# Three weight buffers and six gather rows in place of four and five, in an encoder block with a product-key expert layer

## What was changed

The weight ring has three buffers instead of four. The dense stage's ring, which is those buffers and the two halves of `kv`, has five instead of six. The U and V rings have six buffers instead of five. The bytes of on-chip memory are the same: 8 KB per partition go from one to the other.

```diff
-NRING = 6
+NRING = 5
...
-NW = 4
-NU = 5
-NV = 5
+NW = 3
+NU = 6
+NV = 6
```

## The computation

```python
def reference(x, ...):
    n = rmsnorm(h, g_mix)
    z = n @ w_in                       # q, k, v of branch A and B, two gates
    ...
    mix = gate_a * (oa @ w_branch_a) + gate_b * (ob @ w_branch_b)
    h = h + mix @ w_out
    h = h + peer_ffn(rmsnorm(h, g_ffn), peer_wq, peer_subkeys, peer_u, peer_v)
    return rmsnorm(h, g_final)

def peer_ffn(xn, wq, subkeys, u_tab, v_tab):
    ...                                # top 16 of 128 x 128 keys per head: e_idx, gates
    u = jnp.take(u_tab, ek, axis=0)
    a = jnp.einsum('cd,chkd->chk', xk, u)
    w = gk * jax.nn.gelu(a, approximate=False)
    vv = jnp.take(v_tab, ek, axis=0)
    return jnp.einsum('chk,chkd->cd', w, vv)
```

## Baseline

| what | value |
|---|---|
| time, median of 3 runs | 3473.46 us (3472.63 to 3478.38) |
| profiled execution, its own time | 3469.68 us |
| its span | 3467.9 us |
| PE busy | 2818.7 us, 81% |
| DVE busy | 2509.7 us, 72% |
| POOL busy | 1752.3 us, 51% |
| moved by DMA | 1137.24 MB, mean 328 GB/s |
| weight chunk of 1 MB, issue to landing, median | 8.0 us |
| gather of U rows, of V rows, issue to landing, median | 8.5 us, 8.7 us |
| granted clock of TensorE, mean | 0.918 |

### One profiled run, no edit

The page is one execution under the profiler, slowest core; times in us unless marked ns, Lnnn a source line. Parts: engine busy times, 40 slices in busy tenths (PEclk is TensorE's granted clock), DMA queues, the critical chain, the costliest instruction groups (busy, mean ns, idle before and its releaser), DMA issues. The chain is left out here.

```text
span 3467.9 us, 35596 instructions
## 1 busy us (share of the span) xinstructions
PE 2818.7 (81%) x11359; PEld 1923.5 (55%) x11359; DVE 2509.7 (72%) x5177; ACT 669.0 (19%) x1386; POOL 1752.3 (51%) x1540
## 2 busy tenths in 40 slices
PE   7877788784988887887888878566989889888993
PEld 6776567562566545443466655255656555555651
DVE  3317786698598775899897679997666666666667
ACT  2411441111245210201253111142100000000000
POOL 0000556553565665556655655633556556556565
PEclk9988899997999998999998999787999999999996
DMA  5254879996997899998988998878999999999997
GB/s 178 92 194 141 315 251 399 411 341 215 324 330 258 325 395 379 330 319 293 338 297 298 401 379 311 293 269 297 403 406 406 408 405 398 408 405 405 409 409 282
DMA packets 318005, 1137.24 MB, mean 328 GB/s; under 512 B 32963, under 2 KB 64987, under 8 KB 300668
## 3 DMA queue, kind: packets, MB, share of 16 engines
q0 software_dynamic: 221184, 805.40, 62.7%
q1 hardware_dynamic: 96636, 329.57, 24.7%
HBM read 1104.96 MB, written 29.88 MB: 327 GB/s over the span
## 5 line engine op out<-in xcount | busy, mean ns | idle before, releaser
L1670 POOL DMA_INDIRECT ubuf<-in_peer_u_dram,idx x768 | 889.2, 1158 | 1242.3 <-DVE a L1573 656.2
L1670 POOL DMA_INDIRECT vbuf<-in_peer_v_dram,idx x768 | 862.9, 1124 | 450.9 <-issue 208.8
L1573 DVE CUSTOM_DVE_ANT_0 ubuf<-ubuf,xn 128x1024 f32<-128x1024 f32 x768 | 934.2, 1221 | 187.6 <-DMA ubuf<-in_peer_u_dram,idx 181.2
L1594 DVE SCALAR_TENSOR_TENSOR hcur<-vbuf,w,hcur 128x1024 f32<-128x1024 f32 x556 | 714.7, 1285 | 199.7 <-DMA vbuf<-in_peer_v_dram,idx 197.7
L1002 PE MATMUL ps<-vbuf,diag 128*128 128x512 f32 x848 | 464.3, 680 | 190.2 <-DMA vbuf<-in_peer_v_dram,idx 178.3
L1002 PEld LDWEIGHTS ps<-vbuf,diag 128*128 128x128 f32 x848 | 169.8, 216 | 402.4 <-DMA vbuf<-in_peer_v_dram,idx 253.8
L968 PE MATMUL ps<-qxT,wbuf 128*128 128x256 f32 x1376 | 319.4, 386 | 46.5 <-DMA wbuf<-in_peer_v_dram 45.0
L968 PEld LDWEIGHTS ps<-qxT,wbuf 128*128 128x128 f32 x1376 | 266.9, 194 | 122.2 <-DMA wbuf<-in_peer_v_dram 48.3
L976 PE MATMUL ps<-wbuf,arena 128*128 128x512 f32 x520 | 240.4, 606 | 26.3 <-DVE arena L1566 26.3
L887 PE MATMUL ps<-gwide,wbuf 128*128 128x256 f32 (+2 forms) x1024 | 245.0, 395 | 2.7 <-ACT oT L1125 2.7
L928 PE MATMUL ps<-qxT,wbuf 128*128 128x256 f32 (+2 forms) x1024 | 238.4, 388 | 5.3 <-DMA gwide<-in_skt_dram 5.3
(11 more groups left out here) (191 smaller groups left out, 3287.6 us busy)
## 6 DMA issues: line engine op xcount, KB each, us to landing
wbuf<-in_wpk_dram SPq DMA_DIRECT2D x114, 1024.0 KB, 8.0
wbuf<-in_ut_dram SPq DMA_DIRECT2D x86, 512.0 KB, 7.2
wbuf<-in_peer_v_dram SPq DMA_DIRECT2D x86, 512.0 KB, 9.6
kv<-in_ut_dram SPq DMA_DIRECT2D x42, 512.0 KB, 6.9
kv<-in_peer_v_dram SPq DMA_DIRECT2D x42, 512.0 KB, 9.4
ubuf<-in_peer_u_dram,idx POOLq DMA_INDIRECT x768, 8.5
vbuf<-in_peer_v_dram,idx POOLq DMA_INDIRECT x768, 8.7
g_scratch<-kv SPq DMA_DIRECT2D x11, 1024.0 KB, 5.4
```

The source lines that it names most:

```text
L1573: dve.tensor_tensor_reduce(ubuf[n % NU][:], ubuf[n % NU][:], xn[:, b, :], 1.0, 0.0, ALU.mult, ALU.add, a16[:, n // TOPK % 2, k:k + 1]).the ...
L1594: dve.scalar_tensor_tensor(out=h, in0=vbuf[n % NV][:], scalar=w16[:, n // TOPK % 2, n % TOPK:n % TOPK + 1], in1=h, op0=ALU.mult, op1=ALU.a ...
L1670: pool.indirect_dma_start(rows[n % ring][:], None, table[:, :], bass.IndirectOffsetOnAxis(indices[:, n:n + 1], 0)).then_inc(landed[n % rin ...
```

## A guess before measuring

The prediction took the DMA engines as full from 2400 to about 3380 us and the stretch before as mixed, with waits for rows and weights. Its terms, -25 + 30 + 3 = +8 us, gave 3481 us, between 3435 and 3525 us.

## On the chip

Slower: a run takes 1.9% more time than it did.

The change made the kernel slower: 3541.95 us (median of 4 runs, 3533.74 to 3549.65) against 3474.97 us before in the same comparison, a ratio of 1.0192 with a 95% interval of 1.0166 to 1.0217. That is 67 us.

What follows compares the result with a forecast made beforehand.

Steps and rivals of the forecast that it cites:

- a ring of five blocks costs nothing: Dense stage, 2400 to about 3380 us: DMA engines full at share 1.03, same bytes, enough transfers under way; expected effect nothing.
- the lost lead is exposed at three boundaries in each of four groups: Attention branches: next column pair's weights asked for only after the last pb step; 12 x 2.5 = 30 us lost.
- a chunk of query weights adds 3 us: One chunk of q weights now comes after the key and value pass: 3 us more.
- those boundaries are all that the weights cost: Weights, 90.2 us in 21 waits before: only the branch boundaries, 30 us, and one q chunk, 3 us, were charged.
- The sixth rows are worth 25 us: Mixed stretch, 170 to 2400 us: each gather starts one slot, about 4 us, earlier, hiding row waits; gain 25 us.

## Looking back

### Why the prediction was wrong

The measured change is +67 us, 1.9%; the prediction was +8 us (3481 us, between 3435 and 3525 us). The main cause of the outcome has two parts, each shown alone on the chip. Three weight buffers alone made the kernel 50 us slower (ratio 1.0145), all of it in the front. A dense-stage ring of five blocks alone made it 33 us slower (1.0104), all of it in the dense stage. The sixth gather rows gave 25 us back: the change without them took 3566.75 us, with them 3541.95 us.

- *In the dense stage, where the table streams through in blocks, the DMA engines are full and enough transfers stay under way, so a ring of five blocks costs nothing.* This step failed, and the largest single error of the sum is here: 0 us forecast, 33 us measured. That the DMA engines were full before was right; that they would stay so was not. The stage had six waits of TensorE for a block, one after each later 2 MB load of the gate matrix, which stands ahead of block loads in their queue. Before they took 11.1 us each on the mean, with five blocks 20.0 us. The longer wait also stopped VectorE, and through it the gathers, and behind it the DMA engines ran partly dry: in ten microseconds behind each wait they moved 158 to 341 GB/s, with six blocks 408 to 410. Over the stage that is 392 GB/s in place of 404, for the same bytes. The six waits together grew by 53 us and the stage by 29 us; of the difference 23 us are waits of TensorE for VectorE's weighted scores, which fell from 33.7 to 10.4 us. With six of the eight gate loads left out (the output of the last two tiles is then another), rings of five and of six took 3441.06 and 3442.30 us: five blocks were enough for the steady stream, and the sixth was there for the burst.
- *The weights of the attention branches are asked for one step before their first use, and the lost lead is exposed at three boundaries in each of four groups: 30 us; a chunk of query weights adds 3 us.* The mechanism was right for the branches: TensorE's matmuls waited 40.5 us in 11 waits at exactly this step, against 11.4 us in 6 before, 29 us more. The lengths behind it were somewhat short: steps put at 1.5 and 3.0 us took 1.89 and 3.62 us in the second group. The query chunk in the first group cost nothing: the first matmul that follows it (on the `qb` weights) started at 113.7 us, before at 115.2 us. But a later one did cost: for the second `qb` chunk of the second group TensorE waited 23.6 us, of which 6 us were new (from that group's first `qb` matmul to its first scores it took 45.3 us instead of 39.1 us).
- *That those boundaries are all that the weights cost.* This step failed. It took the weight waits of the kernel before as one sum of 90.2 us; that sum counts each wait for both the weight loads and the matmuls, and of the matmuls' 43.1 us, 31.7 were at the output projection, for which the prediction had no term. There the first chunk also lost its early place with three buffers, because it slipped behind other waits and loads in the load queue's program. TensorE waited 65.8 us in four waits at that projection, 34.7 us before. With the call moved ahead of them these waits fell to 8.2 us and the kernel took 3515.87 us instead of 3541.95 us, 26 us less. As the kernel before already waited 31.7 us there, a part of that gain may be open to it too; this was not tested. Forecast for the weights were 33 us, measured 50 us.
- *The sixth rows are worth 25 us.* The size came out, 25 us give or take 10, but with some luck. The reason given was only partly right: they were said to help only where the DMA engines are not full, ahead of the dense stage. In the profiled executions the front had 6.3 us of a 16.1 us gain, the dense stage 5.3 us and the tail 4.5 us. The gain in the tail is seen in all kernels, which took 65.5 and 65.6 us with six rows and 69.1 to 70.8 us with five; the reason was not tested.

### What to carry to other kernels

A busy share near 1 over a long window does not show that a buffer ring could be shallower: look for the longest single waits in the stage, for what was issued ahead of them, and for what stops next if they grow. A ring can be as deep as it is for one large transfer that shares its queue, not for the steady rate, and leaving out that transfer in both versions shows it with two runs. Where loads are issued in program order by one queue, shortening a lookahead by one does not just move every load one use later: a load that comes to stand on the far side of a wait or of other loads moves by all of them. So follow the queue's program to the points where a call changes sides, and move the urgent call ahead first. That move may pay without the change too (not tested here), so try it on the kernel before as well.

### What the runs showed of the hardware

- The load queue itself stalls behind a slow transfer. Issuing half a block normally takes 0.33 us; the next one behind a 2 MB gate chunk took 11.92 us. That chunk took 34.1 us to land (61 GB/s by its bytes), a 1 MB weight chunk 8.2 us.
- The DMA engines can be full while TensorE starves, and half idle when it runs. With five blocks they moved 400 GB/s during a wait of 19.79 us, and 172 GB/s from 5 to 15 us behind its end, when TensorE was busy all the time.
- A long wait costs more than its length. By the end of the first such wait with the whole change, 19.64 us, the granted clock had fallen to 0.50 (1.2 GHz), and it stayed there for the first 5 us of work: sixteen matmuls of scores took 6.78 us instead of 3.62 us.
- TensorE's longest waits in the dense stage, six of about 20 us, named the V half of a block, though its U half is issued ahead of it on the same queue; both halves are waited for together, and the name is only that of the later one.
- A wait for a DMA can stand as "issue" in the profile: the four waits at the output projection, 65.8 us, named no transfer, and yet 8.2 us were left when only the place of its weight loads was moved.
